# One segment of 576 columns for the first tile and the sample's 64 tokens

### Which function is being tuned?

```python
h = rmsnorm(x, norm_g)
proj = h @ w_in            # a_b a_c a_x a_z | b_in(2x) b_z | c_u c_v c_z | g_a g_b g_c, 1024 columns each
conv_a_out, new_a = causal_dwconv(prev_a, a_c * a_x, conv_a_w)             # 3 taps
y_a = a_b * conv_a_out * silu(a_z)
glu = b_in[..., :W_B] * sigmoid(b_in[..., W_B:])
conv_b_out, new_b = causal_dwconv(prev_b, glu, conv_b_w)                   # 31 taps
y_b = silu(layernorm(conv_b_out + conv_b_b, ln_b_g, ln_b_b)) * silu(b_z)
v = layernorm(gelu(c_v), ln_c_g, ln_c_b)
y_c = gelu(c_u) * chunk_spatial_mix(v, w_s, b_s) * silu(c_z)               # 128-token chunks
m = sum(sigmoid(g_k + gate_b[k]) * (y_k @ w_branch[k]) for k in range(3))
x = x + m @ w_out
```

### What was edited?

The buffers of the first tile become 576 columns wide, and the sample lies in columns 512 to 575. In the first pair's passes one joint segment `JT` stands for tile and sample in every channel-major stage (`groups`); the token-major stages keep them apart (`rgroups`). A product of 576 columns is cut where it crosses a PSUM bank: a single one starts at column 224 of two banks (288 + 288), and a pair lies in three banks (384 + 192, then 320 + 256). The two convolutions, the spatial mix and the writes of the glu still go by parts. In the convolution and its statistics the cuts are 512 + 64.

```diff
-        hT = sb("hT", (128, 2, NCH, TS_), BF16)
+        hT = [sb("hT", (128, NCH, TW), BF16), sb("hT1", (128, NCH, TS_), BF16)]
...
+        def bank_n(n):
+            while True:
+                b = (bptr[0] + 1) // 2 * 2 if n == 2 else bptr[0]
+                if b + n > 8:
+                    b = 0
+                bptr[0] = (b + n) % 8
+                if not any(r in held for r in PSR(*range(b, b + n))):
+                    return b
+        def palloc(n):
+            return bank_n((n + 511) // 512) * 512
+        def cuts(base, n):
+            out, o = [], 0
+            while o < n:
+                w_ = min(n - o, 512 - (base + o) % 512)
+                out.append((o, w_))
+                o += w_
+            return out
...
-        TL = [mk_tile(0), mk_tile(1)]
+        TL = [mk_tile(0, TS_), mk_tile(1, TS_)]
+        JT = mk_tile(0, TW)
...
+        JT.joint, SS.joint = True, False
+        JT.parts = [(TL[0], 0), (SS, TS_)]
...
-                P.groups = [[TL[0], SS], [TL[1]]] if pr == 0 else [[TL[0]], [TL[1]]]
+                P.groups = [[JT if pr == 0 else TL[0]], [TL[1]]]
+                P.rgroups = [[TL[0], SS] if pr == 0 else [TL[0]], [TL[1]]]
...
+        def mm(seg, slot, jj, rhs, rd, b=None):
+            NT = seg.NT
+            if b is None:
+                b = palloc(NT) + (224 if seg.joint else 0)
+            def f(e):
+                ins = None
+                for kk in range(8):
+                    for o, w_ in cuts(b, NT):
+                        ins = e.matmul(pap(b + o, w_), lhsT=wk(slot, kk, jj * 128), rhs=rhs[:, kk, o:o + w_],
                                        start=(kk == 0), stop=(kk == 7))
+                return ins
+            PE(f, tuple(rd) + WR(slot), pres(b, NT), multi=b % 512 == 192)
+            return pap(b, NT), pres(b, NT)
...
             for seg in grp:
-                if seg.smp:
-                    b = S.bank()
-                    outs = [bank_ap(b, NT), ps[:, b * 512 + NT:b * 512 + 2 * NT]]
-                    banks = [b, b]
-                else:
-                    banks = [S.bank(), S.bank()]
-                    outs = [bank_ap(b, NT) for b in banks]
...
+                b3 = bank_n(3) * 512 + 128 if seg.joint else None
+                oa[seg.k] = mm(seg, sl[0], jj, seg.hT, HR(seg), b3)
+                ob[seg.k] = mm(seg, sl[1], jj, seg.hT if src is None else src(seg), HR(seg) if src is None else src_res(seg),
+                               b3 + TW if seg.joint else None)
             return oa, ob
...
                 if not self.held:
-                    for _ in self.grp:
-                        b = S.bank()
-                        S.held.add(b)
+                    for seg in self.grp:
+                        if seg.joint:
+                            bptr[0] = 6
+                        b = palloc(seg.NT)
+                        held.update(pres(b, seg.NT))
                         self.held.append(b)
...
-                mac = {(T, jj): tm.one() for T in range(2) for jj in range(4)}
+                m4 = [tm.pair() for _ in range(4)]
+                mac = {(T, jj): m4[T * 2 + jj // 2] + jj % 2 for T in range(2) for jj in range(4)}
```

More of the change, by code:

```diff
@@ L241, in build_program, with pap, pres @@
         ps = es.enter_context(nc.psum_tensor("ps", [128, 4096], F32))
-        def bank_ap(b, n, rows=128):
-            return ps[0:rows, b * 512:b * 512 + n]
+        def pap(base, n, rows=128):
+            return ps[0:rows, base:base + n]
+        def pres(base, n):
+            return tuple(("ps", u) for u in range(base // 512, (base + n + 511) // 512))
         def PSR(*banks):
             return tuple(("ps", b) for b in banks)
+        held = set()
+        bptr = [0]
+        def bank_n(n):
[15 more added lines that the diff above has]
+            return out
         def ACT(out, in_, func, reads, writes, **kw):
@@ L317, in pcol, with mk_tile @@
             return pc[:, c, l * NR + r:l * NR + r + 1]
-        def mk_tile(T):
+        def mk_tile(T, NT):
             g = Seg()
             g.k, g.T, g.smp = "t%d" % T, T, False
[L323 to L326, removed]
+            g.tk, g.NT, g.NS, g.rows, g.c0 = "p", NT, 4, 128, 0
+            g.st = hT[T].shape[2]
+            g.hT, g.ya, g.yb, g.co = (t[T][:, :, 0:NT] for t in (hT, ya, yb, co))
+            f = co[T][:, :, :].rearrange("p c n -> p (c n)").bitcast(BF16)
+            st = g.st
+            g.v = lambda s: f[:, s * 2 * st:s * 2 * st + 1024]
             g.vres = lambda s: CO(g, s)
-            g.yc = f[:, 4096:8192].rearrange("p (c n) -> p c n", c=NCH)
+            g.yc = f[:, 8 * st:16 * st].rearrange("p (c n) -> p c n", c=NCH)[:, :, 0:NT]
             g.yres = lambda j: (R(g, "co", 4 + j // 2, j % 2),)
-            g.mT = f[:, 0:4096].rearrange("p (c n) -> p c n", c=NCH)
+            g.mT = f[:, 0:8 * st].rearrange("p (c n) -> p c n", c=NCH)[:, :, 0:NT]
             g.mres = lambda j: (R(g, "co", j // 2, j % 2),)
             g.tT = lambda i: tT[:, i]
-            g.mean, g.rstd = mean_bc[:, :], rstd_bc[:, :]
+            g.mean, g.rstd = mean_bc[:, 0:NT], rstd_bc[:, 0:NT]
             g.gfin = gfin
             g.lnk = "p"
+            g.parts = [(g, 0)]
+            g.joint = False
             return g
@@ L350, in build_program @@
         SS.tk, SS.NT, SS.NS, SS.rows, SS.c0 = "s", SAMP, 1, SAMP, TS_
[L351 to L368, removed]
+        SS.hT, SS.mT = JT.hT[:, :, TS_:TW], JT.mT[:, :, TS_:TW]
+        SS.mres = JT.mres
+        vs_ap = smp[:, 0:512].bitcast(BF16)
         SS.v = lambda s: vs_ap
         SS.vres = lambda s: (R(SS, "v"),)
-        tts = [carve(SAMP + KA - 1) for _ in range(2)]
-        SS.tT = lambda i: tts[i]
-        SS.mean, SS.rstd = carve(SAMP), carve(SAMP)
+        SS.tT = lambda i: smp[:, 512 + i * (SAMP + KA - 1):512 + (i + 1) * (SAMP + KA - 1)]
         SS.gfin = gfin_s
-        SS.lnk = "s"
+        JT.joint, SS.joint = True, False
+        JT.parts = [(TL[0], 0), (SS, TS_)]
         def tv(seg, i):
@@ L383, in TR @@
         def TR(seg, i):
-            return ("tmp", i, seg.tk)
+            return TRB(i) if seg.joint else (("tmp", i, seg.tk),)
         def HR(seg):
-            return tuple(R(seg, "hT", s) for s in range(seg.NS))
+            return tuple(R(seg, "hT", s) for s in range(seg.NS)) + (HR(SS) if seg.joint else ())
         def WR(s):
@@ L411, in seg_rows @@
         def seg_rows(P):
-            return [(seg, s) for grp in P.groups for seg in grp for s in range(seg.NS)]
+            return [(seg, s) for grp in P.rgroups for seg in grp for s in range(seg.NS)]
         def row0(seg, P, s):
@@ L495, in emit_load @@
                 MEMSET(wring[:, s, 0:NG * (GW + GWS)], 0.0, WR(s))
-            for seg in P.groups[T]:
+            for seg in P.rgroups[T]:
                 W = seg.NT + 4 * (NM - 1)
@@ L646, in xn_buf, with over @@
                 return vs_ap[0:seg.rows, :], (R(seg, "v"),)
-            f = seg.ya.rearrange("p c n -> p (c n)")
-            return f[:, s * 1024:(s + 1) * 1024], (R(seg, "ya", 2 * s), R(seg, "ya", 2 * s + 1))
+            f = ya[seg.T][:, :, :].rearrange("p c n -> p (c n)")
+            return f[:, s * 1024:(s + 1) * 1024], tuple(R(seg, "ya", c) for c in over(seg, s))
+        def over(seg, s):
+            return range(s * 1024 // seg.st, (s * 1024 + 1023) // seg.st + 1)
         def prep_rows(N, rows, both=False):
@@ L673, in transpose @@
             xv, xres = xn_buf(seg, s)
-            b = S.bank()
-            pv = ps[:, b * 512:(b + 1) * 512].bitcast(BF16)
+            b = palloc(512)
+            pv = pap(b, 512).bitcast(BF16)
             def f(e):
@@ L708, in glu_value @@
                 gl = tb(seg, t2)[:, 0:NT]
[L709 to L721, removed]
+                TT(gl, aa, tv(seg, t1), ALU.mult, ra + TR(seg, t1), TR(seg, t2))
+                for pt, o in seg.parts:
+                    n = pt.NT
+                    if not pt.smp:
+                        q, ti = P.tile[pt.k]
+                        last = ti == TPS - 1
+                        dst = glp.ap()[l, q, j][:, KB - 1 + ti * TS_:KB - 1 + ti * TS_ + TS_]
+                        DMA(dst, gl[:, o:o + n], TR(seg, t2), (("glp", l, q, ti, j),), "gl%d" % (j % 4), eng=P.sq)
+                    else:
+                        last = True
+                        DMA(gls.ap()[l, j][:, KB - 1:KB - 1 + SAMP], gl[:, o:o + n], TR(seg, t2), (("gls", l, j),),
+                            "gs%d" % (j % 2), eng=P.sq)
+                    if last:
+                        TT(pt.gfin[:, j, :], aa[:, o + n - (KB - 1):o + n], tv(seg, t1)[:, o + n - (KB - 1):o + n], ALU.mult,
+                           ra + TR(seg, t1), (R(pt, "gfin"),))
             tm.give(t1, t2)
@@ L754, in stage_glu @@
             assert not P.pend
-            for grp in P.groups:
+            for grp in P.rgroups:
                 for seg in grp:
@@ L783, in chunk, with f @@
                     NT = seg.NT
[L784 to L795 removed]
+                    b = palloc(NT)
```

(133 more changed lines are left out.)

111 lines of the change are left out of this document (31 added, 80 removed).

### Where does the old version spend its time?

How to read it: one execution, slowest core, us unless ns; L and a number is a source line. 1 busy time by engine, 2 the same in 40 slices (tenths; PEclk the granted TensorE clock), 3 DMA queues, 4 the chain that set the end, 5 groups by cost and what they waited for, 6 DMA issues and landing times.

```text
span 4331.6 us, 72957 instructions; the slowest of 8 cores (4301.6 to 4331.6 us)
## 1 busy us (share of the span) xinstructions
PE 4194.7 (97%) x25420; PEld 1952.2 (45%) x25420; DVE 2076.8 (48%) x3275; ACT 1584.4 (37%) x2586; POOL 203.7 (5%) x549
## 2 busy tenths in 40 slices
PE   7999999999989999999999999999999999999998
PEld 3444444444434444444444444444444444444443
DVE  3574444654345543464454643346434554346534
ACT  3254232362422622326252452325333362233622
POOL 0100000100000000100001000010001000010000
PEclk9999999999999999999999999999999999999999
DMA  9886778865787313452154522453235621345212
GB/s 162 153 174 141 160 195 187 179 142 147 165 216 191 116 69 110 143 152 98 69 191 124 149 71 78 145 156 111 78 112 180 147 108 69 124 138 157 85 69 93
DMA packets 194405, 579.63 MB, mean 134 GB/s; under 512 B 34976, under 2 KB 107136, under 8 KB 150528
## 3 DMA queue, kind: packets, MB, share of 16 engines
q1 hardware_dynamic: 159920, 387.12, 30.8%
q0 software_dynamic: 23104, 112.07, 14.1%
q10 hardware_dynamic: 11024, 75.76, 4.9%
HBM read 526.76 MB, written 128.05 MB: 151 GB/s over the span
## 4 chain that ended last, share of the span: by engine, by line
PE 85%; DMA 5%; DVE 3%; ACT 3%; issue 3%; SPq 0%; ACTq 0%; DVEq 0%; another core or an unknown queue 0%; POOL 0%; POOLq 0%
PE ps L616 56%; PE ps L588 14%; PE ps L791 5%; PE ps L1193 4%; PE ps L1012 4%; DMA tmp_t<-xp 1%; DMA glp<-tmp_t 1%; ACT ya L251 1%; ACT tmp_t L251 1%; DVE tmp_t L257 1%; DMA gls<-tmp_t 1%; DVE tmp_t L254 1%; PE ps L680 1%; PE ps L1078 1%; DVE co L254 1%
## 5 line engine op out<-in xcount | busy, mean ns | idle before, releaser
L616 PE MATMUL ps<-hT,wring 128*128 128x512 bf16 x9088 | 2049.0, 380 | 12.7 <-DVE tmp_t L254 7.0
L616 PEld LDWEIGHTS ps<-hT,wring 128*128 128x128 bf16 x9088 | 877.8, 98 | 1074.4 <-issue 46.1
L254 DVE TENSOR_TENSOR tmp_t<-ps,tmp_t 128x512 f32<-128x512 f32 (+1 forms) x756 | 480.6, 638 | 1289.2 <-PE ps L616 1139.1
L251 ACT ACTIVATE tmp_t<-ps 128x512 f32<-128x512 f32 (+3 forms) x966 | 552.3, 586 | 913.6 <-PE ps L616 603.5
L588 PE MATMUL ps<-hT,wring 128*128 128x512 bf16 x3200 | 729.8, 382 | 15.1 <-ACT tmp_t L251 12.0
L251 ACT ACTIVATE tmp_t<-ps,pc 128x512 f32<-128x512 f32 (+1 forms) x432 | 277.8, 647 | 968.9 <-PE ps L616 910.8
L588 PEld LDWEIGHTS ps<-hT,wring 128*128 128x128 bf16 x3200 | 305.5, 98 | 359.8 <-issue 25.4
L251 ACT ACTIVATE tmp_t<-co 128x512 bf16<-128x512 f32 x256 | 157.4, 629 | 472.9 <-DVE co L261 460.6
L254 DVE TENSOR_TENSOR tmp_t<-tmp_t 128x512 f32<-128x512 f32 (+2 forms) x292 | 188.5, 646 | 183.9 <-ACT tmp_t L251 167.7
L791 PE MATMUL ps<-wring 128*32 128x512 bf16 (+1 forms) x4608 | 243.4, 363 | 33.3 <-DVE tmp_t L254 11.9
L1193 PE MATMUL ps<-wring,co 128*128 128x512 bf16 x1024 | 232.3, 385 | 14.1 <-DVE tmp_t L254 14.1
(11 more groups left out here) (105 smaller groups left out, 2401.1 us busy)
## 6 DMA issues: line engine op xcount, KB each, us to landing
wring<-wbf SPq DMA_DIRECT2D x196, 1024.0 KB, 5.8
wring<-wblk POOLq DMA_DIRECT2D x76, 1024.0 KB, 14.3
wbf<-wring ACTq DMA_DIRECT2D x68, 1024.0 KB, 7.5
wring<-glp SPq DMA_DIRECT2D x288, 135.0 KB, 4.5
wring<-cwd SPq DMA_DIRECT2D x128, 256.0 KB, 5.2
tmp_t<-xp SPq DMA_DIRECT2D x56, 512.0 KB, 6.9
tmp_t<-x SPq DMA_DIRECT2D x32, 512.0 KB, 5.5
wring<-glp SPq DMA_DIRECT2D x96, 134.8 KB, 5.1
```

The lines of the kernel that those rows point to most:

```text
L251: S.op("act", lambda e: e.activation(out=out, in_=in_, func=func, **kw), reads=reads, writes=writes)
L254: S.op(eng, lambda e: e.tensor_tensor(out=out, in0=in0, in1=in1, op=op), reads=reads, writes=writes)
L616: ins = e.matmul(outs[i], lhsT=wk(sl[i], kk, jj * 128), rhs=rr[i][:, kk, 0:NT], start=(kk == 0), stop=(kk == 7))
```

### What were the times without the change?

| what | before |
|---|---|
| time, median of 3 runs | 4319.02 us (4318.94 to 4335.95) |
| profiled execution, its own time | 4333.21 us |
| its span on the slowest core | 4331.6 us (cores: 4301.6 to 4331.6) |
| mean granted TensorE clock | 0.991 on that core |
| TensorE matmul busy | 4194.7 us (97%), 25420 instructions |
| TensorE weight load busy | 1952.2 us (45%) |
| VectorE busy | 2076.8 us (48%), 3275 instructions |
| ScalarE busy | 1584.4 us (37%), 2586 instructions |
| GpSimd busy | 203.7 us (5%) |
| chain of work that ended last | PE 85%, DMA 5%, DVE 3%, ACT 3%, issue 3% |

### What did the forecast say?

The prediction took TensorE, 97% of the span busy, to bound the kernel. It summed -7 us from stage A and +9 us from PSUM to +2 us, giving 4321 us, range 4302 to 4340.

### What happened to the run time?

Run time went up by 2.4%.

| what | before | after |
|---|---|---|
| time, median | 4326.31 us (6 runs) | 4432.27 us (6 runs) |
| ratio, 95% interval | | 1.0238 (1.0217 to 1.0259) |
| spans of the 8 cores | 4301.6 to 4331.6 us | 4407.8 to 4430.4 us |
| mean granted TensorE clock, core medians of the two dies | 0.994, 0.993 | 0.984, 0.983 |
| instructions of VectorE, ScalarE | 3275, 2586 | 3045, 2386 |

The account below looks back on a forecast made before the run.

Parts of the forecast that it names:

- Passes without the sample should not move.: Six of eight passes, those without the sample: no change in time, since the change acts only in the first two.
- TensorE gains nothing: Projection pairs with their sample on TensorE: 3.92 us separate or joint, with the same columns and as many matmuls.
- VectorE saves 0.15 us for each merged operation.: Merged products on VectorE in the first two passes: 0.15 us less an instruction, most of it off the path.
- the 7 us hoped for: Second half of stage A, where VectorE is slow: half of TensorE's 13.7 us idle time comes back, -7 us.
- PSUM costs +9 us: Joint pairs landing on just-filled banks where the statistics bank is held: three places a layer, 6 x 1.5 = +9 us.
- The strongest way to be slower: Gate's ScalarE work, after both products, makes TensorE wait at each of 96 joint pairs: 0.4 us each, 4357 us.

### Why was the prediction wrong?

The main cause of the measured 105 us is a dependency that the change made and the prediction did not see. The first tile's chunks grew from 512 to 576 columns, while the normalised rows of 1024 elements stayed packed one behind the other in them. Two neighbouring rows then share a chunk in the bookkeeping that sets the waits, and in each first-layer out stage TensorE's transpose of one row waits for ScalarE's write of the next. With the rows moved apart and nothing else, 86.6 of the 104.9 us of mean span (the mean over the 8 cores) came back, and the kernel took 4346 and 4365 us in place of 4432. The kernel before, with nothing changed but this bookkeeping (the labels of the rows), took 4390 to 4394 us.

- **"Passes without the sample should not move."** This is the step that failed: an effect on the six passes without the sample stood at nothing in the sum. The three out stages of passes 3, 5 and 7 went from 32 to 49 or 50 us, 53 us together, without a joint operation in them. The widened buffers are used in all eight passes; the prediction took the change's reach from the joint segment and left out what is laid over its buffers.
- **TensorE gains nothing from 288 + 288 or 384 + 192 columns in place of 512 + 64.** Right: a pair took 3.92 us before and after. Sixteen 64-column matmuls had cost only 0.46 us.
- **VectorE saves 0.15 us for each merged operation.** Right in size: 757 ns against 691 + 218. But the 7 us hoped for in the second half of stage A, which lies inside the convolution stretch, did not come: the second pass's convolution stretch grew from 150.5 to 164.1 us. On core 1 VectorE was busy 5.4 us less in it (91.6 against 97.0), and TensorE idled about 6 us more. Even with rows apart and two banks for each product the stretch took 154.3 us, so this term of the sum failed too, and no run shows a gain from it.
- **PSUM costs +9 us, from six waits of 1.5 us where the statistics bank is held.** That three banks for a pair cost time was right; the size was too small and the place wrong. With the rows moved apart, two banks for each product instead of three for a pair save 20 us of mean span (4331.9 to 4311.5 us). The wait behind the statistics bank was a single one of about 6 us in each of the two passes, not three of 1.5 us. Moving the next convolution to other banks only moved it to a wait of 7.6 us further on. The prediction netted +9 and -7 to +2.
- **No term for the clock.** The sum priced a wait of TensorE by its own length. In the out stage of pass 3 TensorE waits 12 us longer, and its granted clock goes from 1.00 to 0.86 (from 2.4 GHz throughout to a mean with stretches at 1.2): the same 169 matmuls are busy 5.7 us longer. Over the whole span of core 1, the idle time grew by 66 us and the busy time of the same 25420 matmuls by 31 us: a third of this core's 97 us is no wait but slower matmuls.
- **The strongest way to be slower** (ScalarE's gate work, which begins only after both products of a joint pair, makes TensorE wait at each of the 96 pairs: 4357 us) named a true mechanism but not the main one. With rows apart, two banks for each product and the gate still made to wait for both, the kernel took 4335 us (a single time), 12 us above the kernel before on the same chip (4320 and 4327 us). Without the gate's wait it took 4323 to 4325 us, 7 us above the kernel before on its chip (a mean of 4317 us). The late gate is thus worth some 5 us of the slowest core's time, an estimate from so few runs, and not 38.

What stays open: how the 20 us of the three-bank pairs split between the late gate and the number of bank sets, for which three cores of one execution indicate 11 and 15 of 26 us; why the labels cost 87 us with the joint segment and 67 us without, where the difference lies in passes 1 and 2 alone; and whether the joint segment with rows apart and two banks for each product is level with the kernel before or up to 0.3% slower (ratio 1.0015, 1.0000 to 1.0029).

### What carries over to other kernels?

When a buffer's stride changes, look at everything that is laid over that buffer by another pattern, in every stage and pass, before pricing the operations that the change was made for: a dependency label that two neighbours come to share serialises them although no byte is shared. Find the stages in which the two traces part; here one subtraction of stage lengths showed half of the loss in passes that were thought untouched. Joining a small segment to a large one can pay only where the small instructions cost more than their columns (here 0.46 us for sixteen matmuls, next to nothing), and it is paid for with PSUM banks: two banks for each product were 20 us better here than three shared by a pair.

### What did the runs show of the hardware?

TensorE's waits cost more than their length. In an out stage of the changed kernel, three waits of 4.1 to 4.6 us within 49.2 us went with a granted clock of 0.86, and the 16 matmuls after each wait took 5.3 or 5.4 us in place of 3.6. That the waits bring the clock down is shown by the kernel before with nothing changed but the labels: in the same stage its TensorE idled 14.1 us in place of 1.6, the clock was 0.83 in place of 1.00, and the same 169 matmuls were busy 37.3 us in place of 30.2. The Trainium skill, "TensorE: Matmul & The Clock Gate", section "HAM oscillation — how this bites in real kernels", describes the same thing for a loop that waits for its transfers: each wait drops the clock to half, and each next group of matmuls starts at it. These rows agree in kind, with a difference in time: after the second of the three waits TensorE resumed at half clock, after the first and the third the clock fell 0.8 to 1.1 us after it had resumed.

A 64-column matmul with a weight block of its own, in a run of sixteen, cost 29 ns from start to start, although each weight load is shown with 98 ns.

Starting each plain tile's convolution at bank 0 took about 2 us off each of the six later convolution stretches (130.2 to 128.0 us); this was a by-effect, and its cause is open.
